# Ten RMS norms in a two-block decoder pass: raw transposes, with the token scale applied behind the products

**Profile.** The page is one execution under the profiler, slowest core; times in us unless marked ns, Lnnn a source line. Parts: engine busy times, 40 slices in busy tenths (PEclk is TensorE's granted clock), DMA queues, the critical chain, the costliest instruction groups (busy, mean ns, idle before and its releaser), DMA issues.

```text
span 2086.3 us, 26620 instructions
## 1 busy us (share of the span) xinstructions
PE 1855.0 (89%) x11164; PEld 1482.4 (71%) x11164; DVE 829.3 (40%) x1191; ACT 777.4 (37%) x1123; POOL 295.4 (14%) x138
## 2 busy tenths in 40 slices
PE   6987599989898689998889989989998888989997
PEld 5865444333343279988778789989997778869996
DVE  2553411101111144446853434444444684344443
ACT  4433311001010244445344444444444534444443
POOL 1210100000000011211311112121221131101121
PEclk8978699999999989998999999999999899999999
DMA  8413099999999945553344235553555324433540
GB/s 268 159 63 142 2 418 421 422 421 421 421 421 421 396 145 191 192 192 102 105 142 162 101 127 192 187 182 121 182 182 186 122 86 150 159 110 122 182 162 31
DMA packets 194970, 428.32 MB, mean 205 GB/s; under 512 B 9872, under 2 KB 136096, under 8 KB 170272
## 3 DMA queue, kind: packets, MB, share of 16 engines
q1 hardware_dynamic: 188960, 420.50, 54.8%
q10 hardware_dynamic: 5888, 6.08, 0.9%
HBM read 425.51 MB, written 1.05 MB: 204 GB/s over the span
## 4 chain that ended last, share of the span: by engine, by line
PE 70%; DMA 13%; DVE 8%; ACT 5%; issue 3%; ACTq 0%; POOL 0%; DVEq 0%
PE bank L518 18%; PE bank L519 17%; PE bank L520 17%; DMA arena<-in_expert_w 12%; PE bank L821 6%; PE bank L567 3%; PE bank L858 2%; DVE chunk_lo L1475 1%; ACT chunk_hi L1089 1%; PE bank L798 1%; PE bank L586 1%; ACT gate_tok L1112 1%; PE bank L1038 1%; PE bank L800 1%; PE bank L612 1%
## 5 line engine op out<-in xcount | busy, mean ns | idle before, releaser
L1089 ACT ACTIVATE chunk_hi<-arena 128x1024 fp32r<-128x1024 f32 x416 | 437.2, 1057 | 344.1 <-PE bank L520 344.0
L1475 DVE TENSOR_TENSOR chunk_lo<-arena,chunk_hi 128x1024 fp32r<-128x1024 f32 x312 | 409.9, 1318 | 349.2 <-ACT chunk_hi L1089 348.3
L518 PE MATMUL bank<-normed_T_hi,chunk_hi 128*128 128x256 f32 x1824 | 518.3, 284 | 13.7 <-DVE normed_T_lo L1501 12.3
L519 PE MATMUL bank<-normed_T_lo,chunk_hi 128*128 128x256 f32 x1824 | 516.1, 283 | 0.0
L520 PE MATMUL bank<-normed_T_hi,chunk_lo 128*128 128x256 f32 x1824 | 516.0, 283 | 0.0
L2055 POOL TENSOR_TENSOR chunk_lo<-arena,chunk_hi 128x1024 fp32r<-128x1024 f32 x104 | 251.4, 2417 | 1643.0 <-ACT chunk_hi L1089 1643.0
L518 PEld LDWEIGHTS bank<-normed_T_hi,chunk_hi 128*128 128x128 f32 x1824 | 347.6, 191 | 19.5 <-DVE normed_T_lo L1501 13.3
L519 PEld LDWEIGHTS bank<-normed_T_lo,chunk_hi 128*128 128x128 f32 x1824 | 348.0, 191 | 3.8
L520 PEld LDWEIGHTS bank<-normed_T_hi,chunk_lo 128*128 128x128 f32 x1824 | 347.7, 191 | 0.0
L518 PE MATMUL bank<-chunk_hi,mix_T_hi 128*128 128x512 f32 x512 | 204.8, 400 | 0.9 <-DVE mix_T_lo L1685 0.9
L519 PE MATMUL bank<-chunk_lo,mix_T_hi 128*128 128x512 f32 x512 | 203.1, 397 | 0.0
(11 more groups left out here) (300 smaller groups left out, 1973.2 us busy)
## 6 DMA issues: line engine op xcount, KB each, us to landing
arena<-in_expert_w SPq DMA_DIRECT2D x192, 1024.0 KB, 24.1
arena<-in_ffn_w SPq DMA_DIRECT2D x132, 1024.0 KB, 5.3
arena<-in_w_in SPq DMA_DIRECT2D x32, 1024.0 KB, 5.6
arena<-in_xa_wkv SPq DMA_DIRECT2D x16, 1024.0 KB, 5.3
arena<-in_w_out SPq DMA_DIRECT2D x12, 1024.0 KB, 5.1
arena<-in_xa_wq SPq DMA_DIRECT2D x8, 1024.0 KB, 5.0
arena<-in_xa_wo SPq DMA_DIRECT2D x8, 1024.0 KB, 5.0
k_T<-in_mem ACTq DMA_DIRECT2D x2, 1024.0 KB, 4.8
```

Of the source, the lines that this page charges most:

```text
L518: e.matmul(out_ap, lhs.hi, rhs.hi, start=first, stop=False)
L519: e.matmul(out_ap, lhs.hi, rhs.lo, start=False, stop=False)
L1089: e.activation(chunk_part(c, chunks[c % CHUNKS].hi), chunk_source(c), ACT.Copy).then_inc(*M("chunk_hi", c))
L1475: e.tensor_tensor(lo, chunk_source(c), hi.bitcast(F32), ALU.subtract).then_inc(*M("chunk_lo", c))
```

**Timings so far.**

- time: 2083.89 us, median of 3 (2082.95 to 2090.28)
- the profiled execution: 2088.13 us, span 2086.3 us
- PE (TensorE) busy: 1855.0 us, 89%
- DVE (VectorE) busy: 829.3 us, 40%
- ACT (ScalarE) busy: 777.4 us, 37%
- POOL (GpSimd) busy: 295.4 us, 14%
- low parts on DVE (L1475): 312, 1318 ns each, 409.9 us
- low parts on POOL (L2055): 104, 2417 ns each, 251.4 us
- low pass of a product by 256 columns (L520): 1824, busy 516.0 us
- norm products by the diagonal (L567): 320 + 64 for the memory

**Reference program.**

```python
def rmsnorm(x, g):
    return x * lax.rsqrt(jnp.mean(x * x, axis=-1, keepdims=True) + EPS) * g

# block 1
h = x + hybrid_mixer(rmsnorm(x, norm1_g), w_in, ...)        # gated linear attention + dilated attention, then w_out
h = h + hier_moe(rmsnorm(h, norm2_g), ...)                  # router, 32 experts, top 2
x = rmsnorm(h, final_norm_g)
# block 2, two layers
for l in range(2):
    x = x + 0.5 * swiglu(rmsnorm(x, ffn1_norm[l]), w1, w3, w2)      # 1024 -> 2816 -> 1024
    proj = rmsnorm(x, mix_norm[l]) @ w_in[l]
    q_a, f_a, i_a, g_a, u_b = split(proj)
    x = x + concat([hgrn2_mixer(q_a, f_a, i_a, g_a, ...), multiscale_pool(u_b, ...)]) @ w_out[l]
    x = x + mem_cross_attention(rmsnorm(x, xa_norm[l]), rmsnorm(mem, mem_norm[l]), wq, wkv, wo)
    x = x + 0.5 * swiglu(rmsnorm(x, ffn2_norm[l]), w1, w3, w2)
return rmsnorm(x, final_norm)
```

**Change tried.**

1. A norm transposes the raw residual, token tile by token tile, by the identity. It waits for the residual of that tile only. The gain is still put in with the high and low parts; the token factor is not.
2. The token factor is made beside the products. Where tokens lie on partitions it is put in by the instruction that reads the product (a scale of ScalarE, a scalar operand of VectorE). Where tokens lie on columns, TensorE spreads the diagonal over all partitions (`spread`, two products with a matrix of ones), VectorE copies it to a row (`take_row`) and multiplies the product by it. In the feed-forward this is a new instruction in each of the 22 steps, ahead of the silu; elsewhere it takes the place of a copy.
3. In the feed-forward and HGRN stages the first product waits for the transposed tiles pair by pair rather than for all of them.
4. The adds to the residual of token tile 0 wait for a signal of their own, sent when the last products of that tile are done.
5. GpSimd makes no low parts; VectorE makes all 416.
6. The signals of the router and of the extra expert blocks share semaphores. The scales each have columns of their own.

```diff
-def lo_of(n):
-    return "chunk_lo_pool" if n % SHARE == SHARE - 1 else "chunk_lo"
@@ tensor_program
-            def features(n, out_ap, src):
+            def features(n, out_ap, src, key=None):
...
                 for k in range(DT):
+                    if key and k % 2 == 0:
+                        e.wait_ge(*W("normed_lo", key, k // 2))
                     last = three(out_ap, w[:, k, :], src[:, k, :], k == 0, k == DT - 1)
@@ project
+                    if t == 0 and s in (5, 7):
+                        last.then_inc(*M("half_projected", r, column))
...
-            def turn(key, src, scales, n_tiles, ready):
-                for pair in range(n_tiles // 2):
-                    bank = loose[pair]
-                    if pair == 0:
-                        e.wait_ge(*ready)
-                    for j in range(2):
-                        for t in range(TT):
-                            at = (2 * pair + j) * P
-                            into = bank[:, j * T + t * P:j * T + (t + 1) * P]
-                            if scales is None:
-                                last = e.transpose(into, src[:, t, at:at + P], ident)
-                            else:
-                                last = e.matmul(into, src[:, t, at:at + P], scales[t], start=True, stop=True)
-                    last.then_inc(*M("turned", key, pair))
+            def turn(key, src, n_tiles, ready):
+                for t in range(TT):
+                    e.wait_ge(*ready(t))
+                    for k in range(n_tiles):
+                        last = e.transpose(loose[k // 2][:, k % 2 * T + t * P:k % 2 * T + (t + 1) * P],
+                                           src[:, t, k * P:(k + 1) * P], ident)
+                        if t == TT - 1 and k % 2:
+                            last.then_inc(*M("turned", key, k // 2))
...
             def norm(r):
-                turn(r, resid, [gain_row[:, t * P:(t + 1) * P] for t in range(TT)], DT, W("diagonal", r))
+                turn(r, resid, DT, lambda t: residual(r, t))
+
+            def spread(r, diagonal):
+                e.wait_ge(*W("diagonal", r))
+                for t in range(TT):
+                    last = e.matmul(row_bank(r)[:, t * P:(t + 1) * P], ones, diagonal[:, t * P:(t + 1) * P], start=True,
+                                    stop=True)
+                last.then_inc(*M("rms_spread", r))
@@ tensor_program: ffn
                 norm(r)
-                normed_ready(r)
...
                     if f > 3:
-                        e.wait_ge(*W("hidden", r, f - 4))
+                        e.wait_ge(*W("up_scaled", r, f - 4))
                     for j in range(2):
-                        features(up_chunk(n0, f, j), bank[:, j * T:(j + 1) * T], normed)
+                        features(up_chunk(n0, f, j), bank[:, j * T:(j + 1) * T], normed, r if f == j == 0 else None)
+                        if f == 1 and j == 0:
+                            spread(r, gain_row)
+                    if f == 1:
+                        e.wait_ge(*W("rms_row", r))
@@ scalar_program
             def norm(r, dst, gain):
-                inverse_rms(r, resid, gain_row, lambda t: residual(r, t))
+                room = silus if r[:3] == "ffn" else gain_row
+                square_sums(r, resid, room, 0, residual(r, 0))
                 turned_hi(r, dst, gain, DT)
+                square_sums(r, resid, room, 1, residual(r, 1))
+                square_root(r)
@@ vector_program
+            def take_row(key):
+                e.wait_ge(*W("rms_spread", key))
+                settled(e.tensor_copy(row_of(key), row_bank(key)[:, 0:T]), "rms_row", key)
...
             def norm(r, dst, gain):
+                turned_lo("normed_lo", r, dst, gain, DT)
                 inverse_rms(r)
-                diagonals(r, gain_row)
-                turned_lo("normed_lo", r, dst, gain, DT)
@@ vector_program: add_outputs
                 for t in range(TT):
+                    e.wait_ge(*ready[t])
                     for half in range(2):
                         part = resid[:, t, half * 512:(half + 1) * 512]
-                        e.wait_ge(*ready)
                         last = e.scalar_tensor_tensor(part, y_banks[2 * t + half][:, :], scale, part, ALU.mult, ALU.add)
@@ vector_program: ffn
                 norm(r, normed, gain)
+                diagonals(r, gain_row)
                 for f in range(n_f):
                     for j in range(2):
                         rest_ahead(up_chunk(n0, f, j))
+                    if f == 0:
+                        take_row(r)
                     s, h = silus[:, f % 4 * T:(f % 4 + 1) * T], hidden[:, f % 4 * T:(f % 4 + 1) * T]
+                    up = scaled_up[f % 2][:, 0:2 * T]
+                    e.wait_ge(*W("chunk_used", up_chunk(n0, f, 1)))
+                    e.tensor_tensor(tiles(up), tiles(loose[f % 4][:, :]), on_pair(row), ALU.mult).then_inc(
+                        *M("up_scaled", r, f))
                     e.wait_ge(*W("silu", r, f))
-                    e.tensor_tensor(h, s, loose[f % 4][:, T:2 * T], ALU.mult).then_inc(*M("hidden", r, f))
+                    e.tensor_tensor(h, s, up[:, T:2 * T], ALU.mult).then_inc(*M("hidden", r, f))
@@ vector_program: attention heads of block 1
-                    e.scalar_tensor_tensor(probs[h % 2], y_banks[2 + h % 2][:, :], ATT_HD ** -0.5, const("log_count"),
-                                           ALU.mult, ALU.add).then_inc(*M("masked", h))
+                    for t in range(TT):
+                        at = slice(t * T, (t + 1) * T)
+                        last = e.scalar_tensor_tensor(probs[h % 2][:, at], y_banks[2 + h % 2][:, at],
+                                                      rms_of("att_scale")[:, t:t + 1], const("log_count")[:, at], ALU.mult,
+                                                      ALU.add)
+                    last.then_inc(*M("masked", h))
@@ vector_program: HGRN
-                    e.tensor_copy(z4[:, pair * 512:(pair + 1) * 512], loose[pair][:, :]).then_inc(
-                        *M("forget_logits", layer, pair))
+                    e.tensor_tensor(tiles(z4[:, pair * 512:(pair + 1) * 512]), tiles(loose[pair][:, :]), on_pair(row),
+                                    ALU.mult).then_inc(*M("forget_logits", layer, pair))
@@ gpsimd_program
-            def rest_ahead(n):
-                while taken[0] < min(n + CHUNKS, known[0]):
-                    c = taken[0]
-                    if lo_of(c) == "chunk_lo_pool":
-                        ...
-                        e.tensor_tensor(lo, chunk_source(c), hi.bitcast(F32), ALU.subtract).then_inc(
-                            *M("chunk_lo_pool", c))
-                    taken[0] += 1
```

More of the change, by code:

```diff
@@ L287, in expert_user, with __init__ @@
     return m // 12, m % 12 // 2
-def lo_of(n):
-    return "chunk_lo_pool" if n % SHARE == SHARE - 1 else "chunk_lo"
 class Linear:
-    def __init__(self, name, dk, n_q, q, k, b, arg, factors, gain):
+    def __init__(self, name, dk, n_q, q, k, b, arg, factors, gain, rms):
         self.name, self.dk, self.n_q, self.q, self.k, self.b, self.arg = name, dk, n_q, q, k, b, arg
-        self.factors, self.gain, self.n = factors, gain, n_q * T
+        self.factors, self.gain, self.rms, self.n = factors, gain, rms, n_q * T
 def flat(x):
@@ L419, in build @@
                                                 (flat(q_T[:, 4:8, :]), flat(k_T[:, 4:8, :]))],
-                       vector("hgrn_norm_2", layer)) for layer in range(LAYERS)]
+                       vector("hgrn_norm_2", layer), rms_of(f"hgrn_{layer}")) for layer in range(LAYERS)]
         squares, gated_o = (by_tile(x[:, 0:TT * 512]) for x in (scratch[2], scratch[3]))
@@ L425, in build, with row_of, row_bank, on_pair @@
         pooled = k_T[:, 4:8, :]
-        silus, hidden = scratch[1], scratch[0]
+        silus, hidden, scaled_up = scratch[1], scratch[0], scratch[2:4]
+        row, mem_row, mix_row = attn[:, 2, 0:T], attn[:, 2, T:2 * T], scratch[1][:, 512:512 + T]
+        def row_of(r):
+            return mem_row if r[:3] == "mem" else mix_row if r == "mix" else row
+        def row_bank(r):
+            return loose[3] if r[:3] == "mem" else y_banks[0] if r == "mix" else y_banks[3]
+        def on_pair(x):
+            return x.unsqueeze(1).broadcast_to([P, 2, T])
         def blocks_of(level):
@@ L655, in fill @@
                     if i < 4:
+                        if i == 0:
+                            e.wait_ge(*W("rms_row", "mix"))
                         tokens(n_v + i, y_banks[0:2], normed, i)
@@ L735, in mixer @@
                     head(h)
-                turn("gla", gated_o, None, 4, W("gated_scaled", "gla", 1))
+                turn("gla", gated_o, 4, lambda t: W("gated_scaled", "gla", t))
                 for h in range(4, ATT_HEADS):
@@ L872, in scatter @@
                                                 stop=(2 * pair + 2 == N_EXPERTS and i == 1), skip_group_check=True)
+                        if t == 0 and pair == pairs - 1:
```

(51 more changed lines are left out.)

286 lines of the change are left out of this document (140 added, 146 removed).

**Outcome.** Change in run time: -4.1%.

| | before | after |
|---|---|---|
| time, median | 2083.42 us (2078.76 to 2090.28, 4 runs) | 1999.72 us (1996.93 to 2001.65, 4 runs) |
| ratio, 95% interval | | 0.9592 (0.9573 to 0.9612) |
| span of the profiled execution | 2086.3 us | 1999.6 us |
| mean granted TensorE clock | 0.946 | 0.963 |

The kernel became 84 us (4.1%) faster. The forecast was 2036 us, at most 2062 and at least 2012: the direction was right, the size was not.

What follows compares the result with a forecast made beforehand. The prediction took a serial stretch between stages, with TensorE idle, as the bound where the change acts. 64 us gained less 5 us of spreads and 11 us on VectorE gave 48 us, so 2036 us, between 2012 and 2062.

Steps and rivals of the forecast that it cites:

- the serial stretch between stages: Between two stages TensorE stands still during residual adds, squares, root and diagonal; 71.0 us of waits for diagonals in ten waits.
- About 8 us at each of eight norms, 64 us: Block 1's two norms, both feed-forwards and HGRN of two layers: some 13 us falls to 5 us at each.
- What comes back: 5 us of spreads and 11 us on VectorE: Costs: ten spreads of about 0.5 us, 5 us; more low parts in HGRN and block 1 and split masks, 11 us.
- the 22 multiplies and 16 more low parts: Feed-forward: VectorE stays far below TensorE with 0.7 us multiplies and 1.3 us low parts; last step may cost half a microsecond.
- The cross-attention norms give little: Cross-attention norms are turned behind other products, so the change gains little there; no size given.
- The rival, VectorE in order delaying every feed-forward step by 0.8 us (2100 us): VectorE's low parts delay hidden parts and decay factors in 88 feed-forward steps, eating the gain; slower by over 0.5%: 0.03.

**Why the prediction was wrong in size.**

**The main cause was named rightly: the serial stretch between stages.** With squares, root and diagonal alone put back on the path, the changed kernel took 2039.1 us for 1999.7 us. With the adds and first products alone made to wait for whole results again, it took 2030.8 us. Both runs add waiting and no work, and by the ratios they cost 37 and 29 us. Those two, the transposes (8 us) and the low parts (4 us), each undone by itself, make 78 of the 85 us. That the pieces add up so nearly is no proof that each is independent, since they share the clock.

**"About 8 us at each of eight norms, 64 us": right as a sum, by two errors that cancelled.** A norm after which TensorE can go straight to full work gained 10.5 us and not 8, by the one stretch that holds a norm and a feed-forward alone (202.2 us became 191.7). The stretch was put at 13 us before and 5 us after; by TensorE's timeline it was 14.3 and 4.1 us. (The turn within it, read as about 6.5 us, took 6.0 us.) But the two norms of block 1 together gained 6.5 us: at the start TensorE turned the first norm from 6.7 us on and then stood 9.4 us for the low part of the small weights, and the router's products need all four pairs. The norm ahead of the first feed-forward gained about 7 us (203.1 us became 195.8 from the scaling ahead of it to the feed-forward's last adds). So 6.5 + 7 + 5 x 10.5 is 66 us, and that it meets the 64 us is luck.

**The clock was left out.** TensorE's granted clock goes between 1.2 and 2.4 GHz, and a share of 1.00 is the higher. The trace before has a granted clock of 0.74 to 0.77 in windows of 13 to 15 us around the norms, and the sum priced everything as time on other engines. Before, the turn ran 6.0 us at half clock, and the products behind it stayed at 0.21 us apart until 1418.3 us. Unused products on TensorE during the wait, at six norms, made the kernel before 18 us faster (2066.4 us for 2084.1) without shortening any wait. In the changed kernel the clock in that stretch is 1.00, and no wait there is longer than 1.3 us. With only the waits made whole again there was one of 3.6 us, and the clock fell. How many of the 85 us are the clock's no run separates.

**"What comes back: 5 us of spreads and 11 us on VectorE": this is the step that failed.** The sum took off 5 us for ten spreads (the products that bring the token factors onto a row) and 11 us for the low parts and split masks that VectorE takes on. The sign of the second was wrong. Low parts all on VectorE, alone, made the kernel before 11 us faster (2072.9 us for 2084.1). In HGRN VectorE was 67% to 75% busy, and that was read as a price for more work there. But a low part on GpSimd takes 2.4 us for 1.2, and slows VectorE while it runs: two low parts there took 3.8 us beside one of GpSimd's, for 2.3, and a subtraction in a decay level took 2.8 us for 0.7. A decay level with a GpSimd low part in it took 6.7 us, and 5.5 without. By HGRN's stretches alone, all low parts on VectorE are a gain of 8.3 us in the kernel before, and giving them back to GpSimd costs the changed kernel 7.7 us. Beside its norm's 10.5 us HGRN gained another 4 and 2 us in place of losing. In the feed-forward the 22 multiplies and 16 more low parts cost nothing, as predicted: 1137 products in 160 us for 1132.

**"The cross-attention norms give little": wrong by about 15 us.** Their diagonals were nearly hidden (TensorE waited 1.9 us for each, and still waits 0.8 us at the same place), but their turns and those of the memory norm are TensorE's own time: 5.4 us became 2.0 us, and some 6 us became 3.6 us, in two layers each. With the 2 us of shorter waits that is 14 of the 15 us that the stretches with them gained beyond the feed-forward norm's 10.5 us.

**The rival, VectorE in order delaying every feed-forward step by 0.8 us (2100 us), did not happen.** TensorE has no wait for a hidden part in the waits of the changed kernel.

By the spans the change gained 87 us, 39 more than the 48 forecast. These are 16 us that were charged on top of the norms (the spreads are paid inside their 10.5 us), about 6 us in HGRN, 15 us in cross-attention and memory, and 2 us more: 2 at the norms and 1 at the end, less 1 for the fourth low part ahead of the adds behind the experts.

Of the turns' 12 us about three quarters are the transpose and the rest is the clock. With the identity product in place of the transpose the changed kernel lost 8 us in all, and its cross-attention turns took 3.84 us at a granted clock of 1.00, between the 5.44 us before and the 1.97 us after. Its memory turns took 6.5 and 6.0 us, no less than before, so there the clock gave nothing back.

What stays open: how the gain divides between waits and clock, and the effect of the shared semaphores, which was not tried.

**What to carry to other kernels.**

Where the busiest engine stands still between two stages, list every instruction from its last to its next and ask of each whether the next one needs its result. A row scale does not have to be known before a linear product, only behind it. Then let each piece start by its own part, since waits by tile were worth nearly as much here as four instructions off the path. Price TensorE's waits with the clock, from how far apart the products stand behind them, and don't take the busy share of an engine as the price of more work on it: ask whether the other engine was slower and in its way.

**What the hardware showed that was not expected.**

- Behind a turn of 2 us and a wait of 3.63 us the granted clock had fallen, and the products stayed at half speed for 5.7 us. Even with TensorE busy up to 0.69 us before the turn, a wait of 2.04 us behind it was followed by a fall that lasted 3 us. With waits of 0.30 and 1.27 us it did not fall.
- The same wait does not always cost the same. Behind 5.25 and 5.24 us of waiting for the diagonal, in the kernel before with and without GpSimd's low parts, the same turn took 6.79 and 5.35 us; behind 1.91 us it took 5.44 us in one layer and 3.81 us in the other, in one execution.
- 16 transposes of 128x128 fp32 take 2.0 us with a granted clock at its high level and 3.7 us behind the long wait; 16 fp32 products with a diagonal take 3.8 and 6.0 us (the trace has each as two instructions).
- A 128x1024 fp32 subtraction takes VectorE 1.2 us alone and GpSimd 2.4 us, and side by side they hardly gain. Three on VectorE with one on GpSimd took 5.7 us, and four on VectorE alone 4.6 us. A 128x512 subtraction on VectorE, started within GpSimd's, took 2.8 us for 0.7.
